# A two-layer sequence block on one core: the state-space decay sums with a constant stationary, one copy of z moved ahead, and another order in the last rows

## The chip, the cores and the metric

The kernel runs on one core of a Trainium2 chip. The metric is the device time of one launch in microseconds, median of the runs shown. In what follows PE is TensorE (PEld its weight loads), DVE is VectorE, ACT is ScalarE, POOL is GpSimd and SP is SyncE. PSUM has eight banks, called bank0 to bank7.

## The reference

Two layers over 256 rows of width 1024. The change touches two places of the second layer: the chunked state-space sum (two chunks of 128 rows, two groups of eight heads), and the last step. Cut to these:

```python
def segsum_exp(cs):
    diff = cs[..., :, None] - cs[..., None, :]        # exp(cs[i] - cs[j]) for j <= i, else 0
    ...
    return jnp.exp(jnp.where(mask, diff, -jnp.inf))

    # ssd_chunked: per chunk and group, y_diag = (C B^T * segsum_exp(a_cs)) @ (x * dt)
    # states = B^T (x * dt * decay);  y_off = C @ prev_states * exp(a_cs)
    # mamba2_mixer: y * silu(z), norm per group, norm weight, then @ w_out

    gate = jax.nn.sigmoid(rmsnorm(h, ple_norm[i]) @ ple_w_gate[i] + ple_b_gate[i])
    h = h + gate * (p[i] @ ple_w_proj[i])
    return rmsnorm(h, final_norm)
```

## The kernel before

All weights pass once through the core as units of 1 MB. SP loads a unit into `w_raw`, a ring of four slots; ACT copies it rounded into `w_hi` (type fp32r); DVE writes the rest, `w_lo` (fp32r); PE multiplies hi by hi, hi by lo and lo by hi and raises `unit_used`, which frees the slot. Every engine has its own program, an order written out by hand, and the engines wait for each other by semaphores alone. `ahead(u)` on ACT and DVE splits units up to two past u.

In the second mixer PE's program interleaves the small products of the state-space part with the units of z (four) and of the output projection `mix2_out`. `WEAVE_2` says how many quarter units (`fill_2(step)`, six matmuls each) stand ahead of which small product. The stretch runs in this order: the last unit of xbc; the transposes of the gated half `u_rm` (signal `gm_tr`); five quarters; the transposes of xs (line 1271, they wait for `gm_lo` of DVE and for `xbc_silu` of ACT); five quarters; B's transposes and C B^T (1277, 1281); six quarters, which end z's last unit; the states (1288); `decay_rows(0)` (1296); three quarters of `mix2_out` ("row", they wait until both copies of z out of banks 4 to 7 are done, since they write there); the product of C with the state (1305, it waits for ACT's two copies to `sstate`); and then for n = 0 to 3 `decay_rows(n + 1)`, some quarters, and the products of the scores `att` with x (1320). After the last of them DVE adds, multiplies by z and normalises `y_rm`, and PE, filled with six more quarters, waits for it at line 740.

`decay_rows(n)` puts into bank0 and bank1 the sums that the exponential needs, for eight heads. ACT takes the exponential (line 1773, into `ws_raw` or `ws_t`), DVE multiplies by C B^T (`scored(n)`, line 2505) and PE uses the result. What `decay_rows` multiplies comes from POOL (line 577, tile `steps_in`, in the buffers of `vg_rm` and `u_rm`), which computes it long before, while ACT and DVE finish the convolution of xbc: there DVE's chain is the three taps of each tile (2454), `w_lo` splits (1832) and `y_lo` (1879), and ACT's is the first taps (1725), `y_hi` (1493) and six SiLUs (1749).

At the very end the second product of the gate leaves PE in five pieces: (rows 0 to 127, columns 0 to 511) and (512 to 1023), then rows 128 to 255 with columns 0 to 511, 512 to 767 and 768 to 1023. For each DVE adds the bias (`gate_bias`, 2542), ACT takes the sigmoid (1794), DVE multiplies and adds to `resid` (`gated_in`, 2549 and 2551), ACT sums squares (1800). POOL raises the mean square to the power -0.5 (481), and the rows leave as `resid` times that factor times `row_fin`: in one step of DVE for pieces 0 and 1 (`final_rows`, 2558), in two steps for the others (`by_row`, 2564, before the factor is known; 2592 and ACT's 1815 after it). SP stores pieces 0, 1, 4 and 2, ACT stores piece 3.

Of the kernel before, what the change touches and what calls it, by code (L numbers as in the profile page):

```python
# [28 lines left out]
P = 128  # L29
# [136 lines left out]
def two_layers(nc, io, out):  # L166
# [21 lines left out]
    with ctx:  # L188
        def sb(name, shape, dt=F32, scope=ctx):
            return scope.enter_context(nc.sbuf_tensor(name, shape, dt))  # L190
# [138 lines left out]

        u_rm = sb("u_rm", [P, NHALF, D], F32, m2)  # L330
# [14 lines left out]
        after = sb("after", [P, P], F32, m2)  # L345
        steps_in = [v[:, m, :].rearrange("p (h n) -> p h n", h=8) for v in (vg_rm, u_rm) for m in range(NHALF)]
# [119 lines left out]
        def _(pool):  # L466
# [102 lines left out]
            for n in range(4):  # L569
                m, g = divmod(n, 2)  # L570
                if n == 0:
                    pool.wait_ge(S("dt_adt"), AGAIN["dt_adt"][1] + 1)
                    link(pool.tensor_scalar(after[:, :], consts[:, KIND["tri"], :], -1.0, 1.0, ALU.mult, ALU.add))
                    pool.wait_ge(S("gm_y"), AGAIN["gm_y"][1] + 1)
                if n == 2:
                    pool.wait_ge(S("gm_tr"), 4)
                pool.tensor_tensor(steps_in[n], after[:, :].unsqueeze(1).to_broadcast([P, 8, P]),
                                   dt_s[:, 6, m, 8 * g:8 * g + 8].unsqueeze(2).to_broadcast([P, 8, P]),
                                   ALU.mult).then_inc(S("ssm_steps"), 1)
# [9 lines left out]
            norm(6)  # L589
# [3 lines left out]
        def _(pe):  # L593
# [698 lines left out]
            def decay_rows(n):  # L1292

                pe.wait_ge(S("ssm_steps"), n + 1)
                for i in range(8):
                    mm = pe.matmul(pb[i // 4][:, i % 4 * P:(i % 4 + 1) * P], steps_in[n][:, i, :],  # L1296
                                   consts[:, KIND["tri"], :], start=True, stop=True)
                mm.then_inc(S("ssm_row"), 1)
# [88 lines left out]
        def _(act):  # L1387
# [345 lines left out]
            in_step("xbc", xbc_first_tap)  # L1733
            turned_hi(0, "gm_tr", (0, 1, 2, 3), "gm_out", y2_hi, "gm_hi")
# [17 lines left out]
            act.wait_ge(S("dt_csd"), 3)  # L1752

            act.activation(dt_s[:, 9:11, :, :], dt_s[:, 7:9, :, :], ACT.Exp).then_inc(S("dt_ecs"), 1)
# [8 lines left out]
            behind_2("st")  # L1763
            act.wait_ge(S("ssm_state"), AGAIN["ssm_state"][1] + 1)
# [48 lines left out]
            act.wait_ge(S("out_fin"), AGAIN["out_fin"][1] + 1)  # L1813
# [7 lines left out]
        def _(dve):  # L1821
# [716 lines left out]
            def gate_bias(i):  # L2538

                m, lo, hi, b = PIECES[i]  # L2540
                piece_done(dve, i)
                dve.tensor_tensor(gsig[:, m, lo:hi], pb[b][:, 0:hi - lo], row_ple[:, lo:hi],
                                  ALU.add).then_inc(S("ple_g"), 1)
# [30 lines left out]
            final_rows(0)  # L2574
            gated_in(2)
            gate_bias(3)
            final_rows(1)
            gated_in(3)
            gate_bias(4)
            gated_in(4)  # L2580
# [3 lines left out]
            by_row(3).then_inc(S("out_fin"), 1)  # L2584
            by_row(2)
            dve.wait_ge(S("norm_ss"), 4 * 6 + 5)
            dve.tensor_tensor(norm_s[:, 3:4], norm_s[:, 20:21], norm_s[:, 21:22], ALU.add).then_inc(S("norm_ms"), 1)
            link(by_row(4))
# [55 lines left out]
```

## Time and profile before

| | |
|---|---|
| median of 3 runs | 1089.06 us (1088.99 to 1089.53) |
| profiled execution, device time | 1088.86 us |
| its span | 1087.1 us |
| mean granted clock of TensorE in it | 0.994 |
| PE busy | 1065.9 us, 98% |
| DVE, ACT, POOL busy | 735.0, 513.9, 197.9 us |

The span is from the first to the last instruction or store of the profiled execution; 1.8 us of the device time lie around it. Times in the rows are from the span's start. PE's rows overlap, since matmuls are pipelined: the pace of PE is the distance between the starts of two rows, not the length of one. An fp32 matmul appears as two instructions, an fp32r one as one.

### The profile page before, as it was taken

The page shows a single profiled execution, that of the slowest core. Times are in us where ns is not written, and L with a number is a line of the kernel's source. Part 1 is how long each engine was busy: PE and PEld are TensorE (multiplying, and loading weights), DVE is VectorE, ACT ScalarE, POOL GpSimd, SP SyncE. Part 2 cuts the span into 40 slices and gives each one's busy share as a digit, 9 for nine tenths or more (in the row PEclk, how much of TensorE's full clock was granted, in tenths as well). Part 3 has the DMA queues.
Part 4 walks back from the last instruction along what each step waited for, and adds up shares of the span by engine and source line. Part 5 has one row for each costly group of instructions (what it writes and reads, how often), then busy time and mean ns, then how long its engine had stood idle before and what let it go on. Part 6 is the DMA issues. An engine that isn't in the chain of part 4 may idle for free.

```text
span 1087.1 us, 19267 instructions
## 1 busy us (share of the span) xinstructions
PE 1065.9 (98%) x8012; PEld 943.6 (87%) x8012; DVE 735.0 (68%) x907; ACT 513.9 (47%) x602; POOL 197.9 (18%) x153
## 2 busy tenths in 40 slices
PE   7999999999999999999999999999999999999996
PEld 7978788999899999888888888889878898888885
DVE  6859555578678787547767644699856577675465
ACT  5373342554566555346434334644754544343353
POOL 2001262000002321000332400150400123322000
PEclk9989999999999999999999999999999999999998
DMA  8533323446465555555555555754433565555551
GB/s 282 192 117 117 118 80 118 120 165 230 156 207 170 184 193 183 193 166 193 182 179 184 189 194 180 257 162 156 159 117 102 178 223 187 183 186 191 194 193 39
DMA packets 125445, 185.36 MB, mean 171 GB/s; under 512 B 3200, under 2 KB 96944, under 8 KB 125376
## 3 DMA queue, kind: packets, MB, share of 16 engines
q1 hardware_dynamic: 123264, 177.60, 49.9%
q0 software_dynamic: 1968, 6.65, 1.9%
q8 instruction: 52, 0.85, 0.3%
q14 instruction: 17, 0.14, 0.0%
q10 hardware_dynamic: 144, 0.13, 0.0%
HBM read 183.31 MB, written 1.05 MB: 170 GB/s over the span
## 4 chain that ended last, share of the span: by engine, by line
PE 85%; DVE 7%; ACT 3%; DMA 2%; issue 2%; POOL 0%; SPq 0%; POOLq 0%; DVEq 0%; ACTq 0%
PE bank L637 26%; PE bank L624 21%; PE bank L597 20%; PE bank L689 4%; PE bank L767 3%; DVE w_lo L1832 2%; PE bank L912 2%; DVE xbc_f L2454 1%; PE bank L1362 1%; ACT w_hi L1394 1%; DMA w_raw<-in_w_out 1%; DMA w_raw<-in_ffn_w_up 1%; PE bank L716 1%; PE bank L1296 1%; PE bank L829 1%
## 5 line engine op out<-in xcount | busy, mean ns | idle before, releaser
L1832 DVE TENSOR_TENSOR w_lo<-w_raw,w_hi 128x2048 fp32r<-128x2048 f32 x167 | 392.8, 2361 | 187.5 <-ACT w_hi L1394 186.9
L1394 ACT ACTIVATE w_hi<-w_raw 128x2048 fp32r<-128x2048 f32 x166 | 316.4, 1916 | 149.4 <-DMA w_raw<-in_ffn_w_down 87.4
L597 PE MATMUL bank<-x_both,w_hi 128*128 128x256 f32 x1280 | 231.4, 283 | 0.2
L624 PE MATMUL bank<-x_both,w_hi 128*128 128x512 f32 x640 | 218.5, 394 | 0.0
L597 PEld LDWEIGHTS bank<-x_both,w_hi 128*128 128x128 f32 x1280 | 196.9, 189 | 1.8 <-issue 0.5
L597 PE MATMUL bank<-x_both,w_lo 128*128 128x256 f32 x640 | 180.3, 282 | 0.0
L624 PE MATMUL bank<-x_both,w_lo 128*128 128x256 f32 x640 | 166.1, 280 | 0.0
L624 PEld LDWEIGHTS bank<-x_both,w_hi 128*128 128x128 f32 x640 | 114.8, 188 | 20.5
L637 PE MATMUL bank<-w_hi,x_both 128*128 128x512 f32 x384 | 130.0, 406 | 0.1
L624 PEld LDWEIGHTS bank<-x_both,w_lo 128*128 128x128 f32 x640 | 120.5, 188 | 6.9
L597 PEld LDWEIGHTS bank<-x_both,w_lo 128*128 128x128 f32 x640 | 121.0, 189 | 0.0
L538 POOL CAST h_hi<-hid 128x512 f32 (+1 forms) x33 | 58.6, 1775 | 267.6 <-DVE hid L2341 135.1
L637 PEld LDWEIGHTS bank<-w_hi,x_both 128*128 128x128 f32 x384 | 73.2, 191 | 17.9 <-DVE w_lo L1832 0.5
L637 PE MATMUL bank<-w_hi,h_hi 128*128 128x512 f32 x216 | 84.9, 393 | 0.0
L637 PE MATMUL bank<-w_hi,h_lo 128*128 128x512 f32 x216 | 84.5, 391 | 0.0
L637 PE MATMUL bank<-w_lo,h_hi 128*128 128x512 f32 x216 | 83.8, 388 | 0.0
L637 PE MATMUL bank<-w_lo,x_both 128*128 128x512 f32 x192 | 76.4, 398 | 0.0
L481 POOL TENSOR_TENSOR norm_s<-norm_s 128x1 f32<-128x1 f32 x18 | 10.1, 560 | 282.1 <-DVE norm_s L1861 159.1
L1691 ACT ACTIVATE gate<-gate 128x512 f32<-128x512 f32 x20 | 12.6, 632 | 102.6 <-DVE gate L2335 102.6
L541 POOL TENSOR_TENSOR h_lo<-hid,h_hi 128x512 f32 (+1 forms) x33 | 51.3, 1553 | 4.7 <-POOL h_hi L538 3.9
L637 PEld LDWEIGHTS bank<-w_hi,h_lo 128*128 128x128 f32 x216 | 40.4, 187 | 9.5
L637 PEld LDWEIGHTS bank<-w_lo,h_hi 128*128 128x128 f32 x216 | 40.5, 188 | 8.9
(455 smaller groups left out, 1532.1 us busy)
## 6 DMA issues: line engine op xcount, KB each, us to landing
w_raw<-in_w_in SPq DMA_DIRECT2D x45, 1024.0 KB, 5.0
w_raw<-in_ffn_w_up SPq DMA_DIRECT2D x44, 1024.0 KB, 5.0
w_raw<-in_ffn_w_down SPq DMA_DIRECT2D x33, 1024.0 KB, 4.9
w_raw<-in_ffn_w_gate SPq DMA_DIRECT2D x22, 1024.0 KB, 5.1
w_raw<-in_w_out SPq DMA_DIRECT2D x12, 1024.0 KB, 4.9
w_raw<-in_w_branch_ret SPq DMA_DIRECT2D x4, 1024.0 KB, 5.1
w_raw<-in_ple_w_gate SPq DMA_DIRECT2D x4, 1024.0 KB, 5.0
w_raw<-in_w_branch_rw SPq DMA_DIRECT2D x2, 1024.0 KB, 5.8
```

What stands on the lines that cost most here:

```text
L538: pool.tensor_copy(h_hi[:, bass.ds(at(2 * j, it, 8), 2), :], hid[:, b, :].rearrange("p (i n) -> p i n", i=2)).then_inc(S(name + "_hhi"), 1)
L541: pool.tensor_tensor(h_lo[:, bass.ds(at(2 * j, it, 8), 2), :], hid[:, b, :].rearrange("p (i n) -> p i n", i=2), h_hi[:, bass.ds(at(2 * j, ...
L597: mm = pe.matmul(dst, w[:, w_slot, c0:c0 + P], x, start=(first and n == 0), stop=(last and n == 2))
L624: mm = pe.matmul(dst, w, x, start=(k == 0 and n == 0), stop=(k == KD - 1 and n == 1))
L637: mm = pe.matmul(pb[banks[m][c]][:, :], x[:, k0 + k, m * P:(m + 1) * P], w[:, u % RING, o:o + 512], start=(k0 + k == 0 and n == 0), stop=( ...
L689: mm = pe.matmul(pb[banks[m][c]][:, :], x[:, k_all, m * P:(m + 1) * P], w[:, (u + i) % RING, o:o + 512], start=False, stop=(i == 1 and k = ...
L716: tr = pe.transpose(pb[first_bank + 2 * m + k // 4][:, k % 4 * P:(k % 4 + 1) * P], xn[:, m, k * P:(k + 1) * P], ident)
L767: return pe.matmul(pb[4 + m][:, i * T:(i + 1) * T], x[:, k, m * P:(m + 1) * P], w[:, (u + i) % RING, k * T:(k + 1) * T], start=start, stop ...
L912: mm = pe.matmul(pb[first_bank + q][64 * dst:64 * dst + 64, o:o + 64], left(q, m, t, src), right(q, m, t, src), start=True, stop=True)
L1394: act.activation(w_hi[:, u % RING, :], w_raw[:, u % RING, :], ACT.Copy).then_inc(hi_split, 1)
L1691: act.activation(gate[:, j // 2 % 2, :], gate[:, j // 2 % 2, :], ACT.Silu).then_inc(S(name + "_gate"), 1)
L1832: dve.tensor_tensor(w_lo[:, u % RING, :], w_raw[:, u % RING, :], w_hi[:, u % RING, :], ALU.subtract).then_inc(lo_split, 1)
```

## The change

There are four edits.

1. `decay_rows`. Before, the stationary was POOL's product `steps_in[n][:, i, :]` (another one for each head) and the moving operand the constant triangle, 128 columns in fp32: eight matmuls, 16 instructions. Now the stationary is the constant `after` (one where k > s) and the moving operand is the triangle times the step of each head, split in two fp32r parts so that two passes sum to the full value: four matmuls of 512 columns. POOL makes both parts: eight products of 128x1024 instead of four, and two more operations on 128x32 (`dt_both`). The products read the constant and `dt_both` and go to `steps_hi`, which is laid over `u_rm` and `vg_rm`, and to the halves of `y2_hi` and `y2_lo` that are still free.
2. ACT: the second copy of z (`uvz_copy(5)`) stands ahead of the two copies to `sstate`.
3. ACT: the exponential of the two small decay tiles (`dt_ecs`) stands after the last first tap of xbc, ahead of `y_hi`, and no longer behind the SiLUs.
4. The tail: `final_rows(0)` and `final_rows(1)` move behind the last gate; POOL takes `by_row(2)` and `by_row(3)` and does them ahead of its last power; `gate_bias(3)` comes earlier, and the sum for the first two pieces' squares of the second half ahead of `gated_in(4)`.

```diff
@@ gpsimd
-                    link(pool.tensor_scalar(after[:, :], consts[:, KIND["tri"], :], -1.0, 1.0, ALU.mult, ALU.add))
+                    pool.tensor_scalar(after[:, :], consts[:, KIND["tri"], :], -1.0, 1.0, ALU.mult, ALU.add)
+                    link(pool.tensor_copy(dt_both[:, 0, :, :], dt_s[:, 6, :, :]))
+                    link(pool.tensor_tensor(dt_both[:, 1, :, :], dt_s[:, 6, :, :], dt_both[:, 0, :, :], ALU.subtract))
                     pool.wait_ge(S("gm_y"), AGAIN["gm_y"][1] + 1)
                 if n == 2:
                     pool.wait_ge(S("gm_tr"), 4)
-                pool.tensor_tensor(steps_in[n], after[:, :].unsqueeze(1).to_broadcast([P, 8, P]),
-                                   dt_s[:, 6, m, 8 * g:8 * g + 8].unsqueeze(2).to_broadcast([P, 8, P]),
-                                   ALU.mult).then_inc(S("ssm_steps"), 1)
+                for i in range(2):
+                    ins = pool.tensor_tensor(step_parts[n][i].rearrange("p (h j) -> p h j", h=8),
+                                             consts[:, KIND["tri"]:KIND["tri"] + 1, :].to_broadcast([P, 8, P]),
+                                             dt_both[:, i, m, 8 * g:8 * g + 8].unsqueeze(2).to_broadcast([P, 8, P]),
+                                             ALU.mult)
+                ins.then_inc(S("ssm_steps"), 1)
...
-            norm(6)
+            rsqrt(norm_s[:, 6:7], norm_s[:, 2:3], "norm_ms", 2 * 6 + 1, "norm_rt")
+            for i in (2, 3):
+                m, lo, hi, _ = PIECES[i]
+                pool.wait_ge(S("resid_done"), 4 * 5 + i + 1)
+                pool.tensor_tensor(xn[:, m, lo:hi], resid[:, m, lo:hi], row_fin[:, lo:hi], ALU.mult).then_inc(S("out_fin"), 1)
+            rsqrt(norm_s[:, 7:8], norm_s[:, 3:4], "norm_ms", 2 * 6 + 2, "norm_rt")
@@ tensor
-                for i in range(8):
-                    mm = pe.matmul(pb[i // 4][:, i % 4 * P:(i % 4 + 1) * P], steps_in[n][:, i, :],
-                                   consts[:, KIND["tri"], :], start=True, stop=True)
+                for b in range(2):
+                    for i in range(2):
+                        mm = pe.matmul(pb[b][:, :], after[:, :], step_parts[n][i][:, b * 512:(b + 1) * 512], start=(i == 0),
+                                       stop=(i == 1))
@@ scalar
             in_step("xbc", xbc_first_tap)
+            act.wait_ge(S("dt_csd"), 3)
+            act.activation(dt_s[:, 9:11, :, :], dt_s[:, 7:9, :, :], ACT.Exp).then_inc(S("dt_ecs"), 1)
             turned_hi(0, "gm_tr", (0, 1, 2, 3), "gm_out", y2_hi, "gm_hi")
...
             behind_2("st")
+            act.wait_ge(unit_used, FIRST["z"] + 4)
+            uvz_copy(5)
+            z_copied[0] = 2
             act.wait_ge(S("ssm_state"), AGAIN["ssm_state"][1] + 1)
@@ vector
             gate_bias(2)
-            final_rows(0)
+            gate_bias(3)
             gated_in(2)
-            gate_bias(3)
-            final_rows(1)
             gated_in(3)
             gate_bias(4)
-            gated_in(4)
             dve.wait_ge(S("norm_ss"), 4 * 6 + 4)
             link(dve.scalar_tensor_tensor(out=norm_s[:, 21:22], in0=norm_s[:, 18:19], scalar=RMS_EPS,
                                           in1=norm_s[:, 19:20], op0=ALU.add, op1=ALU.add))
-            by_row(3).then_inc(S("out_fin"), 1)
-            by_row(2)
+            gated_in(4)
+            final_rows(0)
+            dve.wait_ge(S("resid_done"), 4 * 5 + 5)
+            link(by_row(4))
             dve.wait_ge(S("norm_ss"), 4 * 6 + 5)
             dve.tensor_tensor(norm_s[:, 3:4], norm_s[:, 20:21], norm_s[:, 21:22], ALU.add).then_inc(S("norm_ms"), 1)
-            link(by_row(4))
+            final_rows(1)
+            dve.wait_ge(S("out_fin"), AGAIN["out_fin"][1] + 1)
```

On ACT, from the last first taps of xbc to the copies of xs, the program before has these rows (line, operation, out and in; `ACT_TABLE_LOAD` is a change of the table of functions):

```order
L1725 ACTIVATE xbc_f<-bank5,cols 128x256 x2
L1493 ACTIVATE y2_hi<-bank0,cols 128x256 x2
L1493 ACTIVATE y2_hi<-bank1,cols 128x256 x2
L1493 ACTIVATE y2_hi<-bank2,cols 128x256 x2
L1493 ACTIVATE y2_hi<-bank3,cols 128x256 x2
L1749 ACT_TABLE_LOAD
L1749 ACTIVATE xbc_f<-xbc_f 128x512 x6
L1394 ACTIVATE w_hi<-w_raw 128x2048
L1754 ACT_TABLE_LOAD
L1754 ACTIVATE dt_s<-dt_s 128x64
```

In the changed program the same place reads:

```order
L1741 ACTIVATE xbc_f<-bank5,cols 128x256 x2
L1751 ACT_TABLE_LOAD
L1751 ACTIVATE dt_s<-dt_s 128x64
L1509 ACTIVATE y2_hi<-bank0,cols 128x256 x2
L1509 ACTIVATE y2_hi<-bank1,cols 128x256 x2
L1509 ACTIVATE y2_hi<-bank2,cols 128x256 x2
L1509 ACTIVATE y2_hi<-bank3,cols 128x256 x2
L1767 ACT_TABLE_LOAD
L1767 ACTIVATE xbc_f<-xbc_f 128x512 x6
L1410 ACTIVATE w_hi<-w_raw 128x2048
```

A table load and the small exponential now stand ahead of `y2_hi` and of the six SiLUs, and none stands behind them. Later on ACT, around the copies out of the banks of z and of the state, the program before has:

```order
L1762 ACTIVATE bm_rm<-bank0 128x256
L1525 ACT_TABLE_LOAD
L1525 ACTIVATE z_s<-bank6 128x512
L1525 ACTIVATE z_s<-bank7 128x512
L1394 ACTIVATE w_hi<-w_raw 128x2048
L1766 ACTIVATE sstate<-bank2 128x512
L1766 ACTIVATE sstate<-bank3 128x512
L1525 ACTIVATE z_s<-bank4 128x512
L1525 ACTIVATE z_s<-bank5 128x512
L1394 ACTIVATE w_hi<-w_raw 128x2048 x2
```

and the changed one:

```order
L1777 ACTIVATE bm_rm<-bank0 128x256
L1541 ACTIVATE z_s<-bank6 128x512
L1541 ACTIVATE z_s<-bank7 128x512
L1410 ACTIVATE w_hi<-w_raw 128x2048
L1541 ACTIVATE z_s<-bank4 128x512
L1541 ACTIVATE z_s<-bank5 128x512
L1784 ACTIVATE sstate<-bank2 128x512
L1784 ACTIVATE sstate<-bank3 128x512
L1410 ACTIVATE w_hi<-w_raw 128x2048 x2
```

The copies out of bank4 and bank5 have changed places with those to `sstate`, and one table load is gone. On DVE, from the gate's third bias to the end, the program before has (2564 is `by_row`, 2558 `final_rows`):

```order
L2542 TENSOR_TENSOR gsig<-bank4,row_ple 128x256
L2549 TENSOR_TENSOR gsig<-bank3,gsig 128x256
L2551 TENSOR_TENSOR resid<-resid,gsig 128x256
L2582 SCALAR_TENSOR_TENSOR norm_s<-norm_s 128x1
L2564 TENSOR_TENSOR xn<-resid,row_fin 128x256
L2564 TENSOR_TENSOR xn<-resid,row_fin 128x512
L2587 TENSOR_TENSOR norm_s<-norm_s 128x1
L2564 TENSOR_TENSOR xn<-resid,row_fin 128x256
L2592 TENSOR_SCALAR xn<-xn,norm_s 128x256
L2592 TENSOR_SCALAR xn<-xn,norm_s 128x512
```

and the changed one:

```order
L2560 TENSOR_TENSOR gsig<-bank4,row_ple 128x256
L2597 SCALAR_TENSOR_TENSOR norm_s<-norm_s 128x1
L2567 TENSOR_TENSOR gsig<-bank3,gsig 128x256
L2569 TENSOR_TENSOR resid<-resid,gsig 128x256
L2576 SCALAR_TENSOR_TENSOR xn<-resid,norm_s,row_fin 128x512
L2582 TENSOR_TENSOR xn<-resid,row_fin 128x256
L2604 TENSOR_TENSOR norm_s<-norm_s 128x1
L2576 SCALAR_TENSOR_TENSOR xn<-resid,norm_s,row_fin 128x512
L2610 TENSOR_SCALAR xn<-xn,norm_s 128x256
L2610 TENSOR_SCALAR xn<-xn,norm_s 128x512
```

Two products by `row_fin` have left DVE (POOL has them now), and the two fused steps of the first rows stand on either side of the sum that POOL's last power waits for.

## Rows read from the trace of the kernel before

**Rows 1.** The page, busy time of each engine, share of the span, instructions.

```profile
PE 1065.9 (98%) x8012; PEld 943.6 (87%) x8012; DVE 735.0 (68%) x907; ACT 513.9 (47%) x602; POOL 197.9 (18%) x153
```

**Rows 2.** Timeline, 769 to 778 us: start, length, engine, line, operation, [idle before].

```profile
769.32 3.03 ACT L1493 ACTIVATE y_hi<-bank,cols 128x256 fp32r<-128x256 f32 x8
772.37 1.28 ACT L1749 ACT_TABLE_LOAD   x1
773.67 3.24 ACT L1749 ACTIVATE xbc_f<-xbc_f 128x512 f32<-128x512 f32 x6
...
777.48 1.97 PE L1271 MATMUL bank<-consts,xbc_f 128*128 128x128 f32 x16 [0.42 <-DVE y_lo L1879]
```

**Rows 3.** Timeline, 794.5 to 800.5 us.

```profile
797.44 1.95 PE L1296 MATMUL bank<-consts,vg_rm 128*128 128x128 f32 x16
...
797.64 1.08 ACT L1766 ACTIVATE sstate<-bank 128x512 f32<-128x512 f32 x2 [6.42 <-PE bank L1288]
...
798.61 1.09 ACT L1525 ACTIVATE z_s<-bank 128x512 f32<-128x512 f32 x2
...
799.75 0.51 PE L637 MATMUL bank<-w_hi,y_hi 128*128 128x512 f32 x1 [0.37 <-ACT z_s L1525]
```

**Rows 4.** Timeline, 801 to 811 us.

```profile
801.60 4.49 DVE L1832 TENSOR_TENSOR w_lo<-w_raw,w_hi 128x2048 fp32r<-128x2048 f32 x2 [2.74 <-ACT w_hi L1394]
...
804.62 1.09 ACT L1773 ACTIVATE ws_raw<-bank 128x512 f32<-128x512 f32 x2
...
808.59 1.23 DVE L2505 TENSOR_TENSOR ws_raw<-ws_raw,cb 128x1024 f32<-128x1024 f32 x1
...
810.41 1.89 PE L1320 MATMUL bank<-xd_rm,ws_raw 128*128 128x64 f32 x16
```

**Rows 5.** Timeline of PE, `decay_rows(2)` and the first matmuls behind it.

```profile
812.14 1.11 PE L1296 MATMUL bank<-consts,u_rm 128*128 128x128 f32 x8
...
813.90 0.47 PE L637 MATMUL bank<-w_hi,y_hi 128*128 128x512 f32 x1
814.21 0.40 PE L637 MATMUL bank<-w_lo,y_hi 128*128 128x512 f32 x1
814.45 0.39 PE L637 MATMUL bank<-w_hi,y_lo 128*128 128x512 f32 x1
```

**Rows 6.** Timelines of POOL and DVE at three places where they run together.

```profile
767.40 1.89 POOL L577 TENSOR_TENSOR vg_rm<-after,dt_s 128x1024 f32<-128x1024 f32 x1
768.44 2.99 DVE L1832 TENSOR_TENSOR w_lo<-w_raw,w_hi 128x2048 fp32r<-128x2048 f32 x1
...
714.24 4.34 POOL L567 TENSOR_TENSOR vg_rm<-vg_rm,row_ln_b 128x1024 f32<-128x1024 f32 x1
716.23 4.49 DVE L1832 TENSOR_TENSOR w_lo<-w_raw,w_hi 128x2048 fp32r<-128x2048 f32 x1
718.53 4.45 POOL L566 TENSOR_TENSOR vg_rm<-vg_rm,row_ln_g 128x1024 f32<-128x1024 f32 x1
...
220.61 3.60 DVE L1832 TENSOR_TENSOR w_lo<-w_raw,w_hi 128x2048 fp32r<-128x2048 f32 x1 [1.06 <-ACT w_hi L1394]
220.99 1.06 POOL L528 TENSOR_TENSOR kr_rm<-kr_rm,small 128x512 f32<-128x512 f32 x1
```

**Rows 7.** Timeline of the last rows, 1077 to 1085 us.

```profile
1077.27 0.69 DVE L2551 TENSOR_TENSOR resid<-resid,gsig 128x512 f32<-128x512 f32 x1
...
1079.78 0.42 ACT L1800 ACTIVATE gsig<-resid 128x256 f32<-128x256 f32 x1 [0.42 <-DVE resid L2551]
...
1080.19 0.40 ACT L1794 ACTIVATE gsig<-gsig 128x256 f32<-128x256 f32 x1
...
1081.61 1.03 DVE L2564 TENSOR_TENSOR xn<-resid,row_fin 128x256 f32<-128x256 f32 x2
...
1082.79 0.66 POOL L481 TENSOR_TENSOR norm_s<-norm_s 128x1 f32<-128x1 f32 x1 [6.94 <-DVE norm_s L2587]
1083.56 0.75 DVE L2592 TENSOR_SCALAR xn<-xn,norm_s 128x256 f32<-128x256 f32 x2 [0.51 <-POOL norm_s L481]
```

More of the change, by code:

```diff
@@ L328, in two_layers @@
         w_dt_hi, w_dt_lo = w_dt_both[:, :, 0, :], w_dt_both[:, :, 1, :]
+        sx = ExitStack()
+        steps_hi = sb("steps_hi", [P, 4, 8 * P], F32R, sx)
+        sx.close()
         u_rm = sb("u_rm", [P, NHALF, D], F32, m2)
@@ L344, in two_layers @@
         att = (ws_raw, ws_t)
-        after = sb("after", [P, P], F32, m2)
-        steps_in = [v[:, m, :].rearrange("p (h n) -> p h n", h=8) for v in (vg_rm, u_rm) for m in range(NHALF)]
+        after = sb("after", [P, P], F32R, m2)
+        dt_both = sb("dt_both", [P, 2, NHALF, 16], F32R, m2)
+        step_parts = [(steps_hi[:, (n + 2) % 4, :], (y2_hi, y2_lo)[n // 2][:, 8 + n % 2 * 4:12 + n % 2 * 4, :].rearrange(
+            "p a n -> p (a n)")) for n in range(4)]
         y_rm = xbc_f[:, 0:8, :].rearrange("p (h a) n -> p h (a n)", h=2)
@@ L1751, in _ @@
             behind_2("xs")
-            act.wait_ge(S("dt_csd"), 3)
-            act.activation(dt_s[:, 9:11, :, :], dt_s[:, 7:9, :, :], ACT.Exp).then_inc(S("dt_ecs"), 1)
             for m in range(NHALF):
@@ L1812, in _ @@
             piece_squares(4)
-            act.wait_ge(S("out_fin"), AGAIN["out_fin"][1] + 1)
+            act.wait_ge(S("out_fin"), AGAIN["out_fin"][1] + 2)
             act.wait_ge(S("norm_rt"), 2 * 6 + 2)
```

## The prediction

> **What bounds the kernel now.** I read the page first: PE is busy for 98% of the span [rows 1], so an edit pays if it takes matmuls from PE, ends an idle stretch of PE, or shortens what comes after PE's last matmul. Next I looked through the waits of PE from 730 us on and found it idle at the places where the reader sees "[0.42 <-DVE y_lo]" ahead of line 1271 and "[0.37 <-ACT z_s]" ahead of the first matmul of `mix2_out` [rows 2, 3]. Then the timelines, for what would be late next if PE came earlier; there the answer is mostly "the engine beside it, almost at once".
>
> **Cheaper sums.** `decay_rows(2)` starts at 812.14 and the next matmul at 813.90, so one costs 1.76 us of PE. Four fp32r matmuls of 512 columns replace it. PE's pace for this form is 814.45 - 814.21 = 0.24 (rounded; 0.23 over longer stretches), and 813.90 to 814.21 shows that the first fp32r matmul behind an fp32 one takes 0.31 [rows 5]. That extra moves from the quarter into `decay_rows`. A `decay_rows` so costs 4 x 0.23 = 0.92, and saves 0.84. Nothing shows a fp32r matmul with `after` as its stationary, but the stationary of line 637 is fp32r of the same shape. A price of nothing would save 1.76, an fp32 price would be a loss (second rival).
>
> **The copy of z.** `decay_rows(0)` starts at 797.44, and its successor at 799.75 waits for ACT, which did `sstate` at 797.64 and z at 798.61 [rows 3]. ACT had been idle for 6.42 us ahead of `sstate`, and z's last unit ends just before the states' products, at about 795.9. Copied first, z is done at about 795.9 + 1.1 = 797.0, before `sstate` can begin. PE's successor then starts at 797.44 + 0.92 + 0.08 = 798.44: 1.31 us earlier, of which 0.56 is the wait and the rest edit 1. ACT's `sstate` stays where it was, but what follows on ACT moves up by 798.61 - 797.64 = 0.97; I take 0.95 for it.
>
> **How much of it survives.** What follows ACT's copies is two `w_hi`, then DVE's two `w_lo` at 801.60, contiguous for 4.49, then the sums with the state and `scored(0)` at 808.59 to 809.82. All follow one another without a gap, so they move by 0.95, to an end of 808.87. The exponential of n = 0 moves from 804.62 to 803.67 and ends at 804.76; PE would be ready for `decay_rows(1)` at about 804.4 and starts at 804.8. It is through at 805.8, its two quarters (12 x 0.23 = 2.75) at 808.55, and waits until 808.92 for `scored(0)`. The product at 810.41 [rows 4] so moves by 1.49, not by 1.31 + 0.84 = 2.15: ACT and DVE hold back 0.66. For n = 1 and 2 `decay_rows(2)` and `(3)` save 0.84 each, and here ACT's exponential (1.09) and `scored` (1.23) fit into quarters and product (2.75 + 1.73). Together 1.49 + 1.68 = 3.17. DVE's chain to `y_rm` and PE's six quarters beside it both start from there, so neither grows; every load from there on is issued by PE's progress and moves along.
>
> **The exponential ahead of `y_hi`.** It removes a table load between z's two SiLUs, where ACT had time (6.42 idle), which pays nothing. It puts one load and one small exponential, 1.28 + 0.2, ahead of `y_hi` at 769.32. ACT runs from there without a gap to its last SiLU, which ended at 773.67 + 3.24 = 776.91; it now ends at 778.37. Line 1271 waits for it too and started at 777.48 [rows 2]: PE starts at 778.42, so this edit costs 0.94. Everything behind is driven by PE, so the cost stays. It would be nothing if the load were hidden ahead of 769.32 (ACT was idle there for 2.9 us, but the load stands behind the first taps in ACT's order), 1.48 at most if PE had no slack.
>
> The price of that load is read from the rows around the one that is there now. ACT's SiLUs start 0.02 us after the load ends, and the load 0.02 us after `y_hi` [rows 2]: 1.28 is the whole price. A rule speaks against it: the Trainium skill (ScalarE: Activation LUTs, What ACT_TABLE_LOAD costs) puts a drain of about 1.38 us on top of about 1.28. The trace shows no such drain here. By that rule PE would start 1.38 us later still, and the sum below would come to about 1088.0.
>
> **POOL's products.** Eight of 1.89 instead of four. The second of the four starts at 767.40 [rows 6]; if the first of eight ended only then and the other seven took the dearest that the rows show (4.45), the last would end at 798.6, and the last pair is needed at about 816. They hide, as far as they do not disturb DVE. Rows 6 show that they can: the `w_lo` at 768.44 takes 2.99 where half of a pair's 4.49 is usual [rows 4] and ends 2.15 after POOL's product (767.40 + 1.89 = 769.29) has ended. At 716.23 `w_lo` ends at 720.72, 2.14 after POOL's end at 718.58, though POOL's next had been issued at 718.53; and that one then took 4.45, waiting in turn. So I read that a DVE operation with two SBUF inputs and a POOL operation take turns, the one that waits coming next. Read so, `w_lo` at 768.44 loses the same 0.85 as before, and the products that now run on to about 784 delay DVE by at most 2 us an operation in a stretch where it has several us in hand before the states at 795.7. Cost nothing; with the turn lost once (1.8 us more) PE would start 0.9 later than the 778.42.
>
> **The tail.** `gated_in(2)` ends at 1077.27 + 0.69 = 1077.96. POOL's product of piece 2 starts at about 1078.05 and takes 1.06, the one row of 128x512 with two inputs that waits for nobody [rows 6]. DVE's second add (`gated_in(3)`) has two SBUF inputs, is ready at 1078.3, and by the taking of turns starts at 1079.1 and ends at 1079.45. `gate_bias(4)` ends at 1079.8; ACT's squares run 1079.5 to 1080.0 and its sigmoid (0.40) to 1080.3; DVE multiplies and adds (0.42 each and the links) until 1081.3, does `final_rows(0)` until 1081.95 and `by_row(4)` until 1082.35. The sum for POOL's power then starts at 1082.36; before it started at 1082.56, right behind the 1.03 of DVE's two `by_row` [rows 7]. The last scaling starts 0.77 after POOL's power, as before. The gain is 0.2 us. If POOL disturbs nobody it is 1.1; if POOL's product takes 2.2 (half of 4.45) it is a loss of 0.9, since the add at 1078.3 waits for all of it. The stores of pieces 0 and 1 come at about 1082.0 and 1083.2, ahead of the last ones: no cost taken, 0.3 as the bound.
>
> The Trainium skill (GPSIMD Engine Reference, Key points) says that GpSimd shares its SBUF interfaces with VectorE and contends with instructions that have two SBUF inputs; rows 6 agree, with 0.85 us at 768.44.
>
> **The sum.** + 0.94 - 3.17 - 0.2 = -2.43. Against the profiled execution's own 1088.86 this gives 1086.43; that execution lies 0.20 under the median of the runs, so I forecast **1086.6** for the median.
>
> **Rivals.**
> First, the tail's full gain, POOL and DVE side by side: -1.1 instead of -0.2, 1085.7. For it: multiplies out of PSUM are not held up. Against it: 768.44.
> Second, `after` as stationary or POOL's fp32r parts run at the fp32 price: 512 columns in two passes of 0.43, 0.86 a matmul, 3.44 for four instead of 1.76. Then it is + 1.2 at n = 0, + 1.7 for each of n = 1 to 3, + 0.94, - 0.2: about 1096. It turns from gain to loss at some 0.45 us a matmul. Against it: line 637 has the same types.
> Third, and on the same side, POOL does not yield between its products. The third row pair speaks for it: `w_lo` at 220.61 ended 2.16 after POOL's product of 220.99 to 222.05, although it had been issued before that. Then `w_lo` of 768.44 waits for all products up to 767.40 + 7 x 1.87 = 780.5 and ends at 782.6 instead of 771.43. `y_lo` and line 1271 are 11.1 late instead of 0.94: 1096.8. It decides from the second lost turn on. Against it: 716.23.
> Fourth, the edits cancel: one lost turn (0.9) and the dear product in the tail (1.1 more than taken), or the 0.84 of `decay_rows(3)` not reaching the end. Between 1087.2 and 1088.8.
> Fifth, ACT empties its pipeline at a table load that stands behind first taps out of PSUM, for as long as the load itself takes (1.28): PE starts 1.3 us later at line 1271, 1087.9. Against it: the load at 772.37 stands behind `y_hi`, out of PSUM too, without a gap. The rule quoted above would give nearly this.
>
> **How the numbers follow.** Two kernels can be told apart from about 0.2%, 2.2 us, that is below 1086.9 and above 1091.2. The forecast case has 0.47 (its own range 1086.0 to 1087.2), the first rival 0.16, the fourth 0.24, the fifth 0.03, the second 0.02 and the third 0.08. Faster: 0.16 and four fifths of 0.47, about 0.54. Slower: 0.10. No difference: the rest, 0.36. The range is 1085.2 to 1088.8, which leaves out the slow rivals and a part of the first.
>
> **What would show it.** Line 1271 starts at about 778.4 and waits for ACT's SiLU (right) or much later for `y_lo` (third rival). The first matmul of `mix2_out` follows `decay_rows(0)` with no wait for z. `decay_rows` shows four instructions and 0.92 + 0.08. The product of n = 0 waits for DVE's `scored(0)`; with 0.94 in it, it starts at about 809.9, half a microsecond before its 810.41, and line 740 about 2.2 us before its old start. At the end one add of DVE lasts about 1.2 instead of 0.42. I am wrong if DVE's or ACT's chains are not as rigid as I read them, above all if the two `w_lo` or the last taps of xbc come late under POOL's longer work.

## The result and the profile after

The changed kernel takes **1085.4 us** (median of 22 runs, 1082.92 to 1087.9), the kernel before, run beside it, 1087.45 us (22 runs, 1085.46 to 1090.34). The ratio is **0.9977, with a 95% interval of 0.9967 to 0.9987**: about 2.1 us faster. The interval reaches to both sides of 0.998, the bound that the prediction set for "faster". The profiled execution took 1086.38 us with a span of 1084.6 us; before it was 1088.86.

The page's busy line of the changed kernel answers to [rows 1]:

```profile
PE 1062.0 (98%) x7964; PEld 938.4 (87%) x7964; DVE 738.2 (68%) x905; ACT 512.5 (47%) x601; POOL 205.0 (19%) x161
```

PE has 48 instructions fewer. The 32 fp32 matmuls of the four `decay_rows` stood there as 64 (a `decay_rows` of eight matmuls reads x16 in [rows 3]), and 16 took their place. PE is busy 3.9 us less, POOL 7.1 more.

Now the chain of waits of PE from 730 us to the end, in the changed kernel (total us, times, longest):

```profile
PE bank L1286 <- ACT xbc_f L1767: 1.6, 1, 1.6
PE bank L755 <- DVE xbc_f L2546: 0.4, 1, 0.4
PE bank L1312 <- ACT ws_raw L1791: 0.4, 1, 0.4
PE bank L1336 <- DVE ws_raw L2523: 0.3, 1, 0.3
```

The wait for z (0.37 in [rows 3]) is gone. The one of line 755, for the last step of `y_rm`, was there before, at 0.4 as well. Two small ones are new, for the exponential and for `scored(0)`, and the one ahead of the transposes of xs (now line 1286) has changed its releaser from DVE's `y_lo` to ACT's SiLU and grown from 0.42 to 1.55. The timeline of ACT and PE there answers to [rows 2]:

```profile
769.05 1.28 ACT L1751 ACT_TABLE_LOAD   x1
770.35 0.26 ACT L1751 ACTIVATE dt_s<-dt_s 128x64 f32<-128x64 f32 x1
770.51 3.01 ACT L1509 ACTIVATE y_hi<-bank,cols 128x256 fp32r<-128x256 f32 x8
...
773.53 1.28 ACT L1767 ACT_TABLE_LOAD   x1
...
774.83 3.23 ACT L1767 ACTIVATE xbc_f<-xbc_f 128x512 f32<-128x512 f32 x6
...
778.21 1.06 PE L1286 MATMUL bank<-consts,xbc_f 128*128 128x128 f32 x8 [1.55 <-ACT xbc_f L1767]
```

ACT has no gap from 769.05 to 778.06, and PE starts 0.15 later. Further on, `decay_rows(0)`, the copies and `decay_rows(1)` answer to [rows 3, 4]:

```profile
796.61 1.09 ACT L1541 ACTIVATE z_s<-bank 128x512 f32<-128x512 f32 x2 [6.12 <-PE bank L652]
...
797.73 0.80 PE L1312 MATMUL bank<-steps_hi,after 128*128 128x512 f32 x1
...
798.33 1.09 ACT L1784 ACTIVATE sstate<-bank 128x512 f32<-128x512 f32 x2 [0.63 <-PE bank L1303]
798.37 0.39 PE L1312 MATMUL bank<-y_hi,after 128*128 128x512 f32 x1
798.60 0.40 PE L1312 MATMUL bank<-steps_hi,after 128*128 128x512 f32 x1
798.83 0.39 PE L1312 MATMUL bank<-y_hi,after 128*128 128x512 f32 x1
799.07 0.40 PE L652 MATMUL bank<-w_hi,y_hi 128*128 128x512 f32 x1
...
801.33 4.49 DVE L1850 TENSOR_TENSOR w_lo<-w_raw,w_hi 128x2048 fp32r<-128x2048 f32 x2 [1.77 <-ACT w_hi L1410]
...
808.31 1.22 DVE L2523 TENSOR_TENSOR ws_raw<-ws_raw,cb 128x1024 f32<-128x1024 f32 x1
...
809.68 1.97 PE L1336 MATMUL bank<-xd_rm,ws_raw 128*128 128x64 f32 x16 [0.27 <-DVE ws_raw L2523]
```

The successor of `decay_rows(0)` follows at PE's own pace (798.83 to 799.07), and the product of n = 0 waits 0.27 for DVE.

To compare executions I use five stretches between marks that every kernel has: start to the transposes of u; from there to the transposes of xs (line 1271 before, 1286 after); to those of y (740, 755); to DVE's `gate_bias(1)`; to DVE's last scaling. From there to the end it is 3.5 us in all. Each row is one profiled execution, times in us from the traces. The last column is PE's mean granted clock (1.00 is full speed) from 60 to 70 and from 700 to 710 us, both in the first stretch; it is used at the end.

| kernel | start to u | u to xs | xs to y | y to gate_bias(1) | to last scaling | clock |
|---|---|---|---|---|---|---|
| before | 768.21 | 9.27 | 58.00 | 235.44 | 12.64 | 0.66, 1.00 |
| before, again | 768.34 | 9.27 | 57.98 | 235.15 | 12.64 | 0.83, 0.83 |
| after | 767.81 | 10.40 | 54.88 | 235.15 | 12.84 | 0.83, 0.83 |
| after, again | 767.73 | 10.39 | 54.93 | 235.02 | 12.83 | 0.83, 0.83 |
| edit 3 undone | 766.41 | 9.34 | 54.92 | 235.14 | 12.84 | 1.00, 0.83 |
| sums only | 766.71 | 9.34 | 55.87 | 235.16 | 12.63 | 1.00, 1.00 |
| z only | 768.62 | 9.30 | 57.20 | 234.31 | 12.65 | 0.83, 0.83 |
| tail only | 766.28 | 9.29 | 58.00 | 234.38 | 12.85 | 0.83, 1.00 |
| tail undone | 766.39 | 10.40 | 54.91 | 234.41 | 12.65 | 0.83, 1.00 |
| new tail | 768.46 | 10.39 | 54.89 | 235.14 | 11.63 | 0.83, 0.83 |
| best | 767.11 | 9.34 | 54.92 | 234.41 | 11.63 | 0.83, 0.83 |
| best, again | 767.14 | 9.33 | 54.90 | 234.93 | 11.62 | 0.83, 0.83 |
| no product of piece 2 | 766.45 | 10.41 | 54.88 | 234.97 | 12.01 | 0.83, 1.00 |

The second, third and fifth stretch follow the edits to within 0.1 us. They say -3.12 + 1.13 + 0.20 = **-1.8 us** for the change. The first and the fourth do not follow them; more on these further down.

### The profile page after: what moved, and what is told of

It reads as the page before. It is cut to its first block, busy times and chain, and to the rows that moved or that the text cites. A ratio compares the mean times of both kernels' runs of the same rounds, so it can differ in the third digit from the quotient of the medians.

```text
span 1084.6 us, 19178 instructions
## 1 busy us (share of the span) xinstructions
PE 1062.0 (98%) x7964; PEld 938.4 (87%) x7964; DVE 738.2 (68%) x905; ACT 512.5 (47%) x601; POOL 205.0 (19%) x161
## 4 chain that ended last, share of the span: by engine, by line
PE 64%; DVE 2%; ACT 2%; issue 0%; POOL 0%; POOLq 0%; DVEq 0%; ACTq 0%
PE bank L639 21%; PE bank L652 20%; PE bank L612 12%; PE bank L704 4%; PE bank L782 2%; PE bank L1378 1%; PE bank L1192 1%; DVE w_lo L1850 1%; PE bank L731 1%; PE bank L1358 1%; PE bank L1336 1%; ACT w_hi L1410 0%; PE bank L1251 0%; PE bank L1232 0%; DVE resid L2569 0%
## 5 line engine op out<-in xcount | busy, mean ns | idle before, releaser
L652 PEld LDWEIGHTS bank<-w_hi,h_hi 128*128 128x128 f32 x216 | 40.6, 188 | 8.3
```

Source lines behind the costliest of these rows:

```text
L652: mm = pe.matmul(pb[banks[m][c]][:, :], x[:, k0 + k, m * P:(m + 1) * P], w[:, u % RING, o:o + 512], start=(k0 + k == 0 and n == 0), stop=( ...
```

## The experiments

Edit 1 stands for the cheaper sums, edit 2 for z's earlier copy, edit 3 for the small exponential ahead of `y_hi`, edit 4 for the tail. Each ratio is to the kernel before, with its 95% interval.

**Edit 3 undone.**

```diff
             in_step("xbc", xbc_first_tap)
-            act.wait_ge(S("dt_csd"), 3)
-            act.activation(dt_s[:, 9:11, :, :], dt_s[:, 7:9, :, :], ACT.Exp).then_inc(S("dt_ecs"), 1)
...
             behind_2("xs")
+            act.wait_ge(S("dt_csd"), 3)
+            act.activation(dt_s[:, 9:11, :, :], dt_s[:, 7:9, :, :], ACT.Exp).then_inc(S("dt_ecs"), 1)
```

> The changed kernel with one edit undone: ACT's exponential of the two small decay tiles stands behind the six SiLUs again. Theory A (the table load ahead of y_hi costs PE its length less PE's slack): line 1271's successor (the transposes of xs) waits 0.4 us for DVE's y_lo instead of 1.55 for ACT's SiLUs, PE is 1.1 us earlier from there to the end, so 3.1 us (0.9971) faster than the kernel before where the full change is 2.0 to 2.5 faster. Theory B (the load came free and PE's wait there is one of POOL's making, whose eight products now run beside the same stretch): the wait stays at about 1.5 and the time is that of the full change.

Measured: 1083.85 us, ratio 0.9967 (0.9955 to 0.998). From u to xs 9.34 us instead of 10.40, as the first theory had it. The timeline shows ACT's SiLU in time again and `y_lo` as the last releaser:

```profile
767.88 2.67 ACT L1509 ACTIVATE y_hi<-bank,cols 128x256 fp32r<-128x256 f32 x7
770.57 1.28 ACT L1765 ACT_TABLE_LOAD   x1
771.86 3.24 ACT L1765 ACTIVATE xbc_f<-xbc_f 128x512 f32<-128x512 f32 x6
...
775.75 1.42 PE L1286 MATMUL bank<-consts,xbc_f 128*128 128x128 f32 x11 [0.50 <-DVE y_lo L1897]
...
776.92 1.28 ACT L1769 ACT_TABLE_LOAD   x1
```

The load of the exponential now stands at 776.92, where ACT has time, and nothing behind it is later: xs to y is 54.92, against 54.88 in the changed kernel. Edit 3 costs 1.06 us and buys nothing. POOL's eight products, which stayed, cost this stretch 0.07 at most (9.34 against 9.27).

**Sums only** (before with edit 1) and **z only** (before with edit 2):

```diff
+            act.wait_ge(unit_used, FIRST["z"] + 4)
+            uvz_copy(5)
+            z_copied[0] = 2
             act.wait_ge(S("ssm_state"), AGAIN["ssm_state"][1] + 1)
```

> The kernel before with only the new decay sums (POOL's two-part products, four fp32r matmuls with the constant stationary). Theory A: decay_rows takes 1.0 instead of 1.84 us; at n = 0 the gain is eaten by the wait for z's second copy, at n = 1 DVE's scored(0) leaves 0.5 of 0.84, at n = 2 and 3 all of it arrives: 2.2 us faster than before (0.9980). Theory B (all four savings arrive, the waits beside them are loose): 3.4 us faster. Theory C (POOL's longer work delays DVE's w_lo or taps by more than its slack): under 1 us faster, and line 1271 waits for y_lo for 1 us or more.

> The kernel before with only z's second copy ahead of the two copies of the state. Theory A: the 0.56 us wait for z goes, the fp32 sums stay; decay_rows(1) starts 0.5 earlier and nothing else changes: 0.5 us faster (0.9995), not to be told from no change by the times, but visible in the timeline. With 2.2 of the new sums alone this leaves about 0.5 that only both together give. Theory B (the copies of the state are then late for the product with C): no gain.

Measured: sums only 1083.74 us, 0.9966 (0.9954 to 0.9979), xs to y 55.87 (-2.13). z only 1086.26 us, 0.999 (0.9979 to 1.0001), xs to y 57.20 (-0.80; the expectation had been 0.5). By its time, sums only would have fitted the second theory of its expectation (3.4 us); the stretch says the first (2.2). Its first stretch, where the new sums do no work of PE yet, is 1.5 shorter than before's, and PE's granted clock never fell in it (see the table and the last section). With the sums alone, PE waits longer for z (1.23) and waits for DVE at the same place, since ACT's two copies stand in the old order and its exponential is as late as they are:

```profile
796.19 1.08 ACT L1776 ACTIVATE sstate<-bank 128x512 f32<-128x512 f32 x2 [6.34 <-PE bank L1298]
...
797.16 1.09 ACT L1536 ACTIVATE z_s<-bank 128x512 f32<-128x512 f32 x2
...
798.30 0.50 PE L647 MATMUL bank<-w_hi,y_hi 128*128 128x512 f32 x1 [1.23 <-ACT z_s L1536]
...
803.16 1.08 ACT L1783 ACTIVATE ws_raw<-bank 128x512 f32<-128x512 f32 x2
...
808.51 1.97 PE L1331 MATMUL bank<-xd_rm,ws_raw 128*128 128x64 f32 x16 [0.26 <-DVE ws_raw L2515]
```

The two are nearly additive: 2.13 + 0.80 = 2.93 alone, 3.12 together; the expectation had left about 0.5 for both together, and it is 0.19. It arises at n = 0: counted from the transposes of xs, that product comes 0.47 earlier with the sums, 0.80 with z, 1.46 with both.

**Tail only** (before with edit 4) and **tail undone** (the changed kernel without it). The core of edit 4, undone:

```diff
-            gated_in(4)
-            final_rows(0)
-            dve.wait_ge(S("resid_done"), 4 * 5 + 5)
-            link(by_row(4))
+            by_row(3).then_inc(S("out_fin"), 1)
+            by_row(2)
             dve.wait_ge(S("norm_ss"), 4 * 6 + 5)
             dve.tensor_tensor(norm_s[:, 3:4], norm_s[:, 20:21], norm_s[:, 21:22], ALU.add).then_inc(S("norm_ms"), 1)
-            final_rows(1)
+            link(by_row(4))
```

> The kernel before with only the new tail (POOL takes two products by row_fin, the fused steps of the first rows stand behind the last gate). Theory A (POOL and DVE take turns at the second SBUF input): one add of DVE takes 1.25 instead of 0.42 and POOL's last power 1.0 instead of 0.66, so from gate_bias(1) to the last scaling it is 12.8 us instead of 12.64: 0.2 us slower, to the end of the span 16.3 instead of 16.1. Theory B (that was one execution's chance): 11.5 to 11.7 us, and the tail 1 us faster.

> The changed kernel with edit 4 alone undone: the tail's order on DVE and POOL is the old one again. Theory A (edit 4 costs 0.2 us, since DVE's final_rows(1) takes its turn ahead of POOL's last power): from gate_bias(1) to DVE's last scaling 12.64 us instead of 12.84, to the end of the span 16.17 instead of 16.36, POOL's last power 0.66 instead of 0.99, a ratio to before 0.0002 below that of the changed kernel. Theory B (edit 4 gains 0.2 to 1.1 us as forecast): the stretch is 13.0 or more. The stretch from line 1286 to line 755 stays 54.9 in both.

Measured: tail only 1086.53 us, 1.0 (0.9988 to 1.0011), last stretch 12.85; tail undone 1085.88 us, 0.9985 (0.9975 to 0.9996), last stretch 12.65. Edit 4 costs 0.2 us in both. The whole times cannot show that: tail undone came out 0.0008 above the changed kernel, with overlapping intervals, although its tail is shorter. The tail of the changed kernel, on DVE and POOL, answers to [rows 7]:

```profile
1075.33 1.26 POOL L603 TENSOR_TENSOR xn<-resid,row_fin 128x512 f32<-128x512 f32 x1 [2.17 <-DVE resid L2569]
1075.62 1.25 DVE L2569 TENSOR_TENSOR resid<-resid,gsig 128x256 f32<-128x256 f32 x1
...
1079.74 0.16 DVE L2604 TENSOR_TENSOR norm_s<-norm_s 128x1 f32<-128x1 f32 x1
1079.82 0.74 DVE L2576 SCALAR_TENSOR_TENSOR xn<-resid,norm_s,row_fin 128x512 f32<-128x512 f32 x1
1079.98 0.99 POOL L486 TENSOR_TENSOR norm_s<-norm_s 128x1 f32<-128x1 f32 x1 [2.31 <-DVE norm_s L2604]
...
1081.08 0.75 DVE L2610 TENSOR_SCALAR xn<-xn,norm_s 128x256 f32<-128x256 f32 x2 [0.52 <-POOL norm_s L486]
```

DVE's add of 128x256 takes 1.25 instead of 0.42 and ends 0.28 after POOL's product. And POOL's last power, 0.66 in [rows 7], takes 0.99 behind DVE's `final_rows(1)`: POOL is the one that waits there.

**Without POOL's product of piece 2** (the output of rows 128 to 255, columns 0 to 511, lacks the factor):

```diff
-                pool.tensor_tensor(xn[:, m, lo:hi], resid[:, m, lo:hi], row_fin[:, lo:hi], ALU.mult).then_inc(S("out_fin"), 1)
+                if i == 2:
+                    pool.sem_inc(S("out_fin"), 1)
+                else:
+                    pool.tensor_tensor(xn[:, m, lo:hi], resid[:, m, lo:hi], row_fin[:, lo:hi], ALU.mult).then_inc(S("out_fin"), 1)
```

> The changed kernel, but POOL leaves out its product of piece 2 by row_fin, so the output of rows 128 to 255, columns 0 to 511, lacks that factor; DVE's and ACT's work is the same. Theory A (the 1.25 us of DVE's second add, 0.42 when undisturbed, is a turn lost to POOL's product): the add takes 0.42 and the stretch from gate_bias(1) to the last scaling 12.0 us instead of 12.84; POOL's last power still takes 0.99, since final_rows(1) is still ahead of it. Theory B (the add waits for something else, ACT's sigmoid or a write of PSUM): 12.8.

Measured in one execution: last stretch 12.01. The add is back at its own length, the power is not:

```profile
1074.09 0.43 DVE L2572 TENSOR_TENSOR resid<-resid,gsig 128x256 f32<-128x256 f32 x1
...
1077.46 0.75 DVE L2579 SCALAR_TENSOR_TENSOR xn<-resid,norm_s,row_fin 128x512 f32<-128x512 f32 x1
1077.62 0.99 POOL L486 TENSOR_TENSOR norm_s<-norm_s 128x1 f32<-128x1 f32 x1 [2.30 <-DVE norm_s L2607]
```

So the lost turn is what made the 1.25, and with POOL's product gone the end is 0.83 us shorter.

**A new order in the tail.** What runs beside POOL's product of piece 2 reads PSUM, and `final_rows(1)`, which stood beside POOL's power, comes ahead of the sum. A shorter step with two SBUF inputs, `by_row(4)`, stands there now, as in the kernel before:

```diff
             gate_bias(2)
-            gate_bias(3)
+            final_rows(0)
             gated_in(2)
-            gated_in(3)
+            gate_bias(3)
             gate_bias(4)
+            gated_in(3)
+            gated_in(4)
...
-            gated_in(4)
-            final_rows(0)
-            dve.wait_ge(S("resid_done"), 4 * 5 + 5)
-            link(by_row(4))
+            final_rows(1)
...
-            final_rows(1)
+            dve.wait_ge(S("resid_done"), 4 * 5 + 5)
+            link(by_row(4))
```

On ACT, `sigmoid(4)` stands ahead of `piece_squares(3)`.

> The changed kernel with another order in the tail: DVE does final_rows(0) while it waits for the gates, both gate biases (out of PSUM) ahead of gated_in(3), and the sum of squares ahead of by_row(4); ACT's sigmoid(4) comes ahead of piece_squares(3). Theory A (POOL's product and DVE's adds with two SBUF inputs take turns, and what costs is what stands behind the one that waits): with PSUM reads behind POOL's product nothing waits 0.8 us, and from gate_bias(1) to the last scaling it takes 11.4 to 11.7 us instead of 12.84; the span is 1.2 shorter behind gate_bias(1). Theory B (the tail is bound by ACT's sigmoids and squares, whatever DVE's order): 12.5 to 12.9. The rest of the kernel stays, xs to y 54.9.

Measured: 1085.28 us, 0.9975 (0.9965 to 0.9986), last stretch **11.63**, 1.21 shorter.

```profile
1075.83 0.75 DVE L2560 TENSOR_TENSOR gsig<-bank,row_ple 128x256 f32<-128x256 f32 x2
1075.99 1.27 POOL L603 TENSOR_TENSOR xn<-resid,row_fin 128x512 f32<-128x512 f32 x1 [2.19 <-DVE resid L2569]
...
1078.80 0.75 DVE L2576 SCALAR_TENSOR_TENSOR xn<-resid,norm_s,row_fin 128x512 f32<-128x512 f32 x1
...
1079.54 0.42 DVE L2582 TENSOR_TENSOR xn<-resid,row_fin 128x256 f32<-128x256 f32 x1
1079.71 0.66 POOL L486 TENSOR_TENSOR norm_s<-norm_s 128x1 f32<-128x1 f32 x1 [1.29 <-DVE norm_s L2603]
```

DVE's two biases out of PSUM run through beside POOL's product at their own length (0.75 for both), and the power takes 0.66 again, as in the kernel before. One small turn is still lost: the last gate's add, beside POOL's product of piece 3 (0.72 from 1077.69), takes 0.59 instead of 0.42 (1078.11). The whole time does not show the 1.2 us: this build's first stretch was 0.65 longer.

**The best of both kernels:** the changed one with edit 3 undone and the new tail, run twice.

> The changed kernel with edit 3 undone and the tail's new order, everything that the stages so far say pays. Theory A (the stages are independent, PE's order carries each gain to the end): 1.06 + 1.2 = 2.3 us under the changed kernel, ratio to before about 0.9957, line 1286 waits for DVE's y_lo as in the kernel with edit 3 undone (0.5), xs to y 54.9, tail 11.5. Theory B (gains of a stage are given back, as the runs of single edits differ by up to 1.5 us between stages and whole time): ratio 0.9975 or more though the stages show both gains.

> The best kernel again (edits 1 and 2, edit 3 undone, the tail in its new order), for more runs beside more of before. Theory A (it is 4.9 us under before, as its first five runs said): ratio 0.9954 again, within 0.0006. Theory B (the stages' own sum, 3.1 + 1.0 = 4.1 us, is all there is and the rest was the luck of few runs): ratio 0.9962. A slower repeat than 0.9967 speaks against both.

Measured: 1082.73 us, 0.9954 (0.9938 to 0.997), and 1082.47 us, 0.9956 (0.9941 to 0.9971): about 4.8 us faster than before, and 2.4 (by the ratios) to 2.8 (by the medians) faster than the changed kernel. That gains of a stretch are given back (0.9975) lies outside both intervals. The stretches account for -3.08 + 0.07 - 1.01 = -4.0. Which of the two theories on the remaining 0.8 holds is not settled, as the interval takes in 0.9954 and 0.9962.

**Both kernels again, unaltered.**

> The changed kernel once more, unaltered, for one profile. Open is why the stretch from line 755 to gate_bias(1) takes 235.15 us in all three kernels with edit 1 so far and 234.3 to 234.6 (a DMA stall taken off) in the three without it, with the pace of the gate projection's matmuls, 512 columns, at 0.2317 to 0.235 against 0.2283 to 0.230. Theory P (the pace belongs to the built program): this execution shows 235.15 again, and 767.8 from the start to the transposes of u within 0.3. Theory Q (the pace and the start differ from one execution to the next): one of the two is off by 0.4 us or more.

> The kernel before once more, unaltered, for one profile. Theory P (an executed program repeats its own times): 768.2 from the start to the transposes of u, 58.0 from line 1271 to line 740, 12.64 in the tail, each within 0.15; the idle 0.86 us of PE behind a late unit of weights at 850.67 is the one thing that may be gone, and then line 740 to gate_bias(1) takes 234.6 instead of 235.44. Theory Q (the level changes with each execution): the start or the stretch behind line 740 is off by more than 0.4 with the stall taken off.

Measured: the table's rows. Three programs were profiled twice. The first stretch came back within 0.13 us each time, and yet it lies anywhere from 766.3 to 768.6 in kernels whose work in it is the same up to some 760 us. The stretch from y to `gate_bias(1)` differed by 0.29, 0.13 and 0.52 between two executions of one program. Neither theory is right for the whole: the start repeated (P), the fourth stretch did not (Q). Three pairs do not show that the start belongs to the program, as it goes largely with the granted clock (last section), and in each pair the two clock means of the table add up to the same. That edit 1 costs 0.8 us in the stretch from y, as the first six traces suggested, is refuted by tail undone (234.41) and best (234.41), which have edit 1. The idle 0.86 us of PE in the first profile of before was not there in the second, but the stretch took 235.15 and not the 234.6 that this would give.

## Why the prediction was right, and where not

**The level.** This step failed: "that execution lies 0.20 under the median of the runs, so I forecast 1086.6 for the median". The three runs shown (1088.99 to 1089.53) lay close together and 1.6 us above the 1087.45 that 22 runs of the same kernel gave. Three near-equal runs were taken for a level. The forecast of 1086.6 so came out 1.2 above the measured 1085.4: against 1087.45 it is a gain of 0.85, and 2.05 was measured. From the right level, the prediction's -2.43 gives 1085.0. Why those three lay high is not on record. In later runs of this kernel the high ones have the lower granted clock: of 23 beside the first experiments, seven with a mean of 0.996 have the median 1085.6, three with 0.993 have 1089.8.

**Cheaper sums and z: right in mechanism and size.** Forecast -3.17, measured -3.12. Relative to the transposes of xs, the product of n = 0 came 1.46 us earlier (forecast 1.49) and waited 0.27 for `scored(0)`, as the step "ACT and DVE hold back 0.66" had it. From product to product it is 5.54 and 5.46 us instead of 6.33 and 6.34: 0.79 + 0.88 = 1.67 (forecast 1.68). From the third product to the transposes of y it is 12.41, before 12.40. `w_lo` kept its 4.49.

**The exponential ahead of `y_hi`: a term sized too small.** Forecast +0.94, measured +1.13 (1.06 against the kernel with it undone). The step that was sized too small is "PE starts at 778.42, so this edit costs 0.94". Counted from the transposes of u, ACT's last SiLU ended at 8.70 before and at 10.25 after: 1.55 us later, where 1.48 had been added. The load begins only at 769.05, 1.24 behind the transposes of u, where `y_hi` used to begin after 1.11: `y_hi` (769.32) overlapped the last first taps, which ran until 769.43, and the load starts 0.02 after their end:

```profile
768.41 1.02 ACT L1725 ACTIVATE xbc_f<-bank,cols 128x256 f32<-128x256 f32 x2 [2.89 <-PE bank L597]
...
768.01 1.02 ACT L1741 ACTIVATE xbc_f<-bank,cols 128x256 f32<-128x256 f32 x2 [2.89 <-PE bank L612]
```

The first line is from the kernel before, the second from the changed one. And the slack was 0.42, not the 0.54 used: PE starts 0.15 after the SiLU's end. No drain showed on either side of the load, which ends at 770.33 while the next instruction starts at 770.35; with this the fifth rival is refuted. By the Trainium skill (ScalarE: Activation LUTs, What ACT_TABLE_LOAD costs) a drain of some 1.4 us comes on top of the load; PE would then have started, as an estimate, at about 779.6. The trace disagrees, with 778.21.

**The tail: wrong in sign.** Forecast -0.2, measured +0.2. The taking of turns was foreseen, for the add: it was to end 1.15 us after it was ready, and took 1.25. The step that failed is "The last scaling starts 0.77 after POOL's power, as before". It starts 1.10 after it (1079.98 to 1081.08): the edit puts `final_rows(1)` beside the power, and the prediction asked about turns only for DVE's add, though they hold for POOL as well. That is 0.33 of the 0.4 between forecast and trace; the add's 0.10 is about the rest. The Trainium skill (GPSIMD Engine Reference, Key points) has the two engines contend where VectorE reads two SBUF inputs; the trace agrees, with 1.25 instead of 0.42 there, and with no loss where DVE read PSUM (0.75 for two).

**The rivals.** The first, the tail's full gain (-1.1), was refuted by the add's 1.25; it was there to be had in another order (-1.0 against before). The second, the fp32 price, was refuted: 0.23 between matmuls of `decay_rows`. The third, that POOL does not yield between its products, was refuted here:

```profile
767.07 1.89 POOL L585 TENSOR_TENSOR y_hi<-consts,dt_both 128x1024 fp32r<-128x1024 f32 x1
...
768.11 2.99 DVE L1850 TENSOR_TENSOR w_lo<-w_raw,w_hi 128x2048 fp32r<-128x2048 f32 x1
768.92 3.94 POOL L585 TENSOR_TENSOR steps_hi<-consts,dt_both 128x1024 fp32r<-128x1024 f32 x1
```

DVE's `w_lo` waits for one product and takes the next turn; then POOL's third product waits (3.94 instead of 1.89). The fourth rival (the edits cancel) named events that did not show: no further turn was lost ahead of line 1286, POOL's product took 1.26, not 2.2, and the saving of `decay_rows(3)` reached the end. But its 1087.2 lies 1.9 under the 1089.06 that the prediction started from, so by size alone the stretches' sum of -1.8 stands at its edge. That the measured difference of medians (-2.05) is so near the forecast one is in part luck: the stretches that no edit touched (the first and the fourth) are together 0.7 us shorter in the changed kernel, in both pairs of profiles, and make up for the 0.6 by which the touched ones fell short.

## What to carry to other kernels

Where two engines take turns, ask at every place who waits, and let the critical one meet an operation out of PSUM or none: the same steps in another order gave 1.2 us. Move a table load only into a stretch where its engine idles ahead of the work that is waited for; ahead of rigid work it costs its 1.28 us and an overlap lost, less the slack. Judge an edit of under 0.2% by its own stretch between two marks that lie close around it, and take the level from many runs, since three equal ones can be 1.6 us off. Before a difference in a stretch that no edit touched is put down to the build, compare the granted clock inside it.

## What the runs showed of the hardware

A taken turn holds up tiny instructions as well. POOL's power of 128x1 takes 0.55 us beside DVE's bias out of PSUM (1072.62 in the changed kernel), and 0.66 or 0.99 beside a DVE step with two SBUF inputs. In both cases it ends 0.4 after that step: before, DVE ends at 1083.05 and POOL at 1083.45; after, at 1080.56 and 1080.97.

Up to the transposes of u, before and tail only do the same work and need 768.2 and 766.28 us; so do after (767.8) and tail undone (766.39). Most of this goes with PE's granted clock. These are the rows from 60 to 70 and from 700 to 710 us of before, tail only, after and tail undone, in this order (busy time and instructions of PE, PEld, DVE, ACT and POOL, then PE's granted clock, DMA's share and GB/s):

```profile
60.00:70.00 10.00, 10.00 (x38) 8.35 (x39) 5.12 (x5) 8.42 (x10) 0.00 (x0) 0.66 0.32 106
700.00:710.00 10.00, 10.00 (x66) 8.96 (x65) 8.23 (x12) 6.60 (x5) 0.40 (x1) 1.00 0.58 201
...
60.00:70.00 10.00, 10.00 (x46) 8.12 (x46) 6.47 (x6) 8.19 (x10) 0.00 (x0) 0.83 0.32 106
700.00:710.00 10.00, 10.00 (x65) 8.94 (x65) 8.15 (x15) 6.47 (x5) 1.33 (x2) 1.00 0.37 126
...
60.00:70.00 10.00, 10.00 (x46) 8.18 (x45) 6.41 (x6) 8.26 (x10) 0.00 (x0) 0.83 0.32 106
700.00:710.00 10.00, 10.00 (x59) 8.88 (x58) 8.09 (x14) 6.59 (x5) 1.15 (x2) 0.83 0.37 126
...
60.00:70.00 10.00, 10.00 (x45) 8.21 (x46) 6.10 (x6) 8.56 (x10) 0.00 (x0) 0.83 0.33 106
700.00:710.00 10.00, 10.00 (x66) 8.97 (x65) 8.10 (x15) 6.57 (x5) 1.23 (x2) 1.00 0.38 126
```

A mean of 0.83 over the 10 us is a third of them at the lower of the two levels (1.2 instead of 2.4 GHz), 0.66 is two thirds. What it costs can be read between two marks of PE. From its first matmul of `act_w` with `small_w` (59.6 us) to its first of `pm` with `small_w` (70.6) it is 9.37 or 9.38 us in the two executions that stayed at full clock, 10.96 to 11.02 with 0.83, and 12.62 with 0.66: 1.6 and 3.2 us lost. From the first transpose of `ws_raw` (704.6) to the first matmul of `dt_s` (729.5) it is 23.4 to 23.5 at full clock and 24.5 to 24.9 with 0.83. So 1.6 of the 1.9 us between before and tail only, and all of the 1.4 between after and tail undone, are the clock. With these costs taken off, the first stretch is 764.4 to 765.5 in all executions but sums only, which has no low clock in it and needs 766.7; that part stays open. Why the clock fell in one execution and not in another is not shown. What it moves is as large as the whole change. From 710 us until PE's last matmuls it stayed at full speed in all of these executions, so the second and third stretch are free of it, and in the fifth it fell only behind the last matmuls. The fourth, too, ran at full clock in all of them; its 234.3 to 235.4 have another cause, which stays open.
